# Chunks of 64 tokens instead of 128 in the gated DeltaNet heads of a hybrid decoder layer

### What is the reference?

```python
DN_CHUNK = 64
def chunk_gated_delta_rule(q, k, v, beta, g):
    ...
    g = jnp.cumsum(g, axis=-1)
    k_beta = k * beta[..., None]
    v_beta = v * beta[..., None]
    decay = jnp.exp(jnp.where(causal, g[..., :, None] - g[..., None, :], -jnp.inf))
    a_mat = jnp.einsum('bhnid,bhnjd->bhnij', k_beta, k) * decay * (1.0 - eye)
    t_mat = lax.linalg.triangular_solve(eye + a_mat, jnp.broadcast_to(eye, a_mat.shape),
                                        left_side=True, lower=True, unit_diagonal=True)
    u = jnp.einsum('bhnij,bhnjd->bhnid', t_mat, v_beta)
    w = jnp.einsum('bhnij,bhnjd->bhnid', t_mat, k_beta * jnp.exp(g)[..., None])
    attn = jnp.einsum('bhnid,bhnjd->bhnij', q, k) * decay

    def step(state, xs):
        q_c, k_c, u_c, w_c, g_c, attn_c = xs
        v_new = u_c - jnp.einsum('bhck,bhkv->bhcv', w_c, state)
        o_c = (jnp.einsum('bhck,bhkv->bhcv', q_c * jnp.exp(g_c)[..., None], state)
               + jnp.einsum('bhij,bhjv->bhiv', attn_c, v_new))
        g_last = g_c[..., -1:]
        state = (state * jnp.exp(g_last)[..., None]
                 + jnp.einsum('bhck,bhcv->bhkv', k_c * jnp.exp(g_last - g_c)[..., None], v_new))
        return state, o_c
```

### What does the change do?

The chunk length goes from 128 to 64 tokens, so the state passes through eight chunks instead of four. A block of 128 tokens then holds two chunks, and the masks keep them apart; the top level of the inversion, which joined the two halves, is left out. In the chunk loop the matmuls and VectorE's instructions work on half of the rows; `fill(2)` becomes `fill(1)` twice a chunk, and the convolution steps and weight splits are spread over eight chunks.

```diff
--- before.py
+++ after.py
@@ -34,7 +34,7 @@
 KT = D_MODEL // P
 DN_H, DIL_H, NSA_H, NSA_G = 6, 4, 6, 2
 NSA_R = NSA_H // NSA_G
-CHUNK = 128
+CHUNK = 64
 N_CHUNK = SEQ // CHUNK
 D_FF = 5632
 FT = D_FF // P
@@ -47,7 +47,7 @@
 SCALE = HD ** -0.5
 BIG = 1e30
 
-FILL_NORM, FILL_A, FILL_AT, FILL_Y, FILL_D, FILL_UW, FILL_C = 10, 2, 3, 2, 2, 3, 2
+FILL_NORM, FILL_A, FILL_AT, FILL_Y, FILL_D, FILL_UW = 10, 2, 3, 2, 2, 3
 QW = 512
 RING = 8
 AHEAD = 4
@@ -56,10 +56,10 @@
 
 C_G, C_BETA, C_GC, C_BG, C_KD = range(5)
 
-LEVELS = (2, 4, 8, 16, 32, 64)
-
-(K_ID, K_ONE, K_TRI, K_ML, K_MU, K_M1, K_M1T, K_REV) = range(8)
-K_LV = 8
+LEVELS = (2, 4, 8, 16, 32)
+
+(K_ID, K_ONE, K_TRI, K_BLK, K_ML, K_MU, K_M1, K_M1T, K_REV) = range(9)
+K_LV = 9
 N_CST = K_LV + len(LEVELS)
 
 N_SMALL = 2 * DN_H + 3 * NSA_H
@@ -467,7 +467,7 @@
                 pe.wait_ge(g_ok, 1)
                 flat = gr[:].rearrange("p h b -> p (h b)")
                 nc.tensor.matmul(W[2][:, 0:DN_H * TB], cst[:, K_TRI, :], flat, start=True, stop=True)
-                nc.tensor.matmul(W[3][:, 0:DN_H * TB], cst[:, K_ONE, :], flat, start=True, stop=True).then_inc(g_cum, 1)
+                nc.tensor.matmul(W[3][:, 0:DN_H * TB], cst[:, K_BLK, :], flat, start=True, stop=True).then_inc(g_cum, 1)
 
             def small_act(act):
                 act.wait_ge(ps_small, 1)
@@ -598,21 +598,23 @@
                 fill(FILL_UW)
 
                 for c in range(N_CHUNK):
-                    cc = slice(c * CHUNK, (c + 1) * CHUNK)
+                    b, o = c // 2, CHUNK * (c % 2)
+                    rows, cc = slice(o, o + CHUNK), slice(c * CHUNK, (c + 1) * CHUNK)
+                    cb = slice(b * P, (b + 1) * P)
                     if c == 0:
                         pe.wait_ge(uw_a, 2 * h + 2)
                         pe.wait_ge(ready_v, 2 * h + 2)
                     pe.wait_ge(s_v, (N_CHUNK + 1) * h + c + 1)
-                    nc.tensor.matmul(W[1][:, cc], B["wT"][:, cc], S[:], start=True, stop=True)\
+                    nc.tensor.matmul(W[1][rows, cb], B["wT"][:, cc], S[:], start=True, stop=True)\
                         .then_inc(v_ps, 1)
-                    nc.tensor.matmul(W[3][:, cc], B["qg"][:, cc], S[:], start=True, stop=False)
-                    fill(FILL_C)
+                    nc.tensor.matmul(W[3][rows, cb], B["qg"][:, cc], S[:], start=True, stop=False)
+                    fill(1)
                     pe.wait_ge(vn_v, N_CHUNK * h + c + 1)
-                    nc.tensor.matmul(W[2][:, 0:P], B["kdec"][:, cc], B["vn"][:, cc],
+                    nc.tensor.matmul(W[2][:, 0:P], B["kdec"][rows, cb], B["vn"][rows, cb],
                                      start=True, stop=True).then_inc(s_ps, 1)
-                    nc.tensor.matmul(W[3][:, cc], B["attnT"][:, cc], B["vn"][:, cc],
-                                     start=False, stop=True).then_inc(s_ps, 1)
-                    fill(FILL_C)
+                    nc.tensor.matmul(W[3][rows, cb], B["attnT"][rows, cc.start:cc.stop],
+                                     B["vn"][rows, cb], start=False, stop=True).then_inc(s_ps, 1)
+                    fill(1)
                 fill(1000)
                 pe.wait_ge(osc_v, h + 1)
                 for b in range(TB):
@@ -758,18 +760,20 @@
                 sp_lo(16)
                 dve.wait_ge(uw_a, 2 * h + 2)
                 for c in range(N_CHUNK):
-                    cc = slice(c * CHUNK, (c + 1) * CHUNK)
+                    b, o = c // 2, CHUNK * (c % 2)
+                    rows, cb = slice(o, o + CHUNK), slice(b * P, (b + 1) * P)
                     dve.wait_ge(v_ps, N_CHUNK * h + c + 1)
-                    nc.vector.tensor_tensor(B["vn"][:, cc], B["u"][:, cc], W[1][:, cc], ALU.subtract)\
+                    nc.vector.tensor_tensor(B["vn"][rows, cb], B["u"][rows, cb], W[1][rows, cb], ALU.subtract)\
                         .then_inc(vn_v, 1)
                     end = (c + 1) * CHUNK - 1
                     dve.wait_ge(s_v, (N_CHUNK + 1) * h + c + 1)
                     dve.wait_ge(s_ps, 2 * N_CHUNK * h + 2 * c + 1)
                     nc.vector.scalar_tensor_tensor(S[:], S[:], B["EG"][:, end:end + 1], W[2][:, 0:P],
                                                    ALU.mult, ALU.add).then_inc(s_v, 1)
-                    for _ in range(3):
+                    next(convs, None)
+                    if c % 2:
                         next(convs, None)
-                    if c in (1, 3) and splits > EARLY:
+                    if c in (3, 6) and splits > EARLY:
                         split_lo(dve, 1)
                 for _ in convs:
                     pass
@@ -1662,6 +1666,7 @@
 
 def constant_tiles():
     i, j = np.arange(P)[:, None], np.arange(P)[None, :]
+    same = i // CHUNK == j // CHUNK
 
     def level(b):
         return (i // (2 * b) == j // (2 * b)) & ((i // b) % 2 == 1) & ((j // b) % 2 == 0)
@@ -1669,9 +1674,10 @@
     out = np.zeros((P, N_CST, P), np.float32)
     out[:, K_ID] = i == j
     out[:, K_ONE] = 1
-    out[:, K_TRI] = i <= j
-    out[:, K_ML] = np.where(i > j, 0, BIG)
-    out[:, K_MU] = np.where(i <= j, 0, -BIG)
+    out[:, K_TRI] = same & (i <= j)
+    out[:, K_BLK] = same
+    out[:, K_ML] = np.where(same & (i > j), 0, BIG)
+    out[:, K_MU] = np.where(same & (i <= j), 0, -BIG)
     out[:, K_M1] = level(1)
     out[:, K_REV] = i + j == P - 1
     out[:, K_M1T] = level(1).T
```

### Where does the old version spend its time?

One profiled execution on the slowest core, in us unless ns is written; L12 is line 12 of the kernel. 1 busy time (PEld: TensorE's weight loads), 2 busy tenths in 40 slices (PEclk: granted clock), 3 DMA queues, 4 the chain that ended last, 5 costly groups with the idle time before them and its releaser, 6 DMA issues.

```text
span 2788.0 us, 33817 instructions
## 1 busy us (share of the span) xinstructions
PE 2628.1 (94%) x12024; PEld 2124.7 (76%) x12024; DVE 1315.3 (47%) x2196; ACT 874.3 (31%) x1628; POOL 77.0 (3%) x54
## 2 busy tenths in 40 slices
PE   6999989889999886998999999999999999999997
PEld 4777777777788553886888888888888888888886
DVE  5555666633244555334444444444344444444444
ACT  3433333323234333223332223232223232323223
POOL 0001111100000000000000000000000000000002
PEclk9999999999999996998999999999999999999999
DMA  6111111112235001521322222222222223222222
GB/s 239 72 65 34 60 64 64 49 65 98 76 117 208 14 38 68 204 99 57 110 101 98 97 91 91 106 94 103 91 91 91 102 95 106 91 92 103 91 94 91
DMA packets 44219, 259.34 MB, mean 93 GB/s; under 512 B 5136, under 2 KB 7056, under 8 KB 15292
## 3 DMA queue, kind: packets, MB, share of 16 engines
q1 hardware_dynamic: 44092, 257.62, 25.7%
HBM read 245.37 MB, written 12.23 MB: 92 GB/s over the span
## 4 chain that ended last, share of the span: by engine, by line
PE 52%; DVE 0%; ACT 0%; issue 0%; DVEq 0%; ACTq 0%
PE bank L221 34%; PE bank L1502 18%; ACT fin_squares L1606 0%; DVE xs L1649 0%; DVE xs L1648 0%; DVE xs L1564 0%; DVEq L1467 0%; ACT fin_rs L1609 0%; ACT L1609 0%; DVE fin_rs L1643 0%; ACTq L1605 0%; DVEq L1628 0%
## 5 line engine op out<-in xcount | busy, mean ns | idle before, releaser
L221 PE MATMUL bank<-h_hi,w_hi 128*128 128x512 f32 x2272 | 915.4, 403 | 12.2 <-DVE w_lo L182 6.9
L221 PE MATMUL bank<-h_lo,w_hi 128*128 128x512 f32 x2272 | 889.3, 391 | 0.0
L221 PE MATMUL bank<-h_hi,w_lo 128*128 128x512 f32 x2272 | 888.5, 391 | 0.0
L182 DVE TENSOR_TENSOR w_lo<-w_raw,w_hi 128x512 fp32r<-128x512 f32 x840 | 557.4, 711 | 470.5 <-ACT w_hi L173 468.9
L173 ACT ACTIVATE w_hi<-w_raw 128x512 fp32r<-128x512 f32 x840 | 489.5, 624 | 707.5 <-PE bank L1502 314.9
L221 PEld LDWEIGHTS bank<-h_hi,w_hi 128*128 128x128 f32 x2272 | 429.4, 189 | 103.0 <-issue 10.2
L221 PEld LDWEIGHTS bank<-h_lo,w_hi 128*128 128x128 f32 x2272 | 428.7, 189 | 91.8
L221 PEld LDWEIGHTS bank<-h_hi,w_lo 128*128 128x128 f32 x2272 | 429.5, 189 | 86.7 <-issue 3.2
L1502 PE MATMUL bank<-w_lo,g_hi 128*128 128x512 f32 x704 | 279.1, 396 | 0.0
L1502 PE MATMUL bank<-w_hi,g_lo 128*128 128x512 f32 x704 | 279.1, 396 | 0.0
L1502 PE MATMUL bank<-w_hi,g_hi 128*128 128x512 f32 x704 | 279.1, 396 | 0.0
(11 more groups left out here) (274 smaller groups left out, 1992.3 us busy)
## 6 DMA issues: line engine op xcount, KB each, us to landing
w_raw<-in_weights SPq DMA_DIRECT2D x210, 1024.0 KB, 4.8
xs<-in_x SPq DMA_DIRECT2D x4, 1024.0 KB, 13.6
mix_scratch<-head_out SPq DMA_DIRECT2D x16, 256.0 KB
xs<-in_x SPq DMA_DIRECT2D x1, 4096.0 KB, 17.7
out<-xs SPq DMA_DIRECT2D x4, 1024.0 KB, 6.1
nsa_tab<-toeplitz_scratch SPq DMA_DIRECT2D x1, 2688.0 KB, 11.2
xs<-bias_scratch SPq DMA_DIRECT2D x10, 256.0 KB, 5.1
toeplitz_scratch<-xs SPq DMA_DIRECT2D x10, 256.0 KB
```

What stands on the lines that cost most here:

```text
L182: nc.vector.tensor_tensor(w_lo[:, s, :], raw_quarter(dve_q), w_hi[:, s, :].bitcast(F32), ALU.subtract).then_inc(lo_done, 1)
L221: m = nc.tensor.matmul(PB[pb][:], a[:, s, k], b[:, kt, :], start=(kt == 0 and n == 0), stop=(kt == KT - 1 and n == 2))
```

### How fast was the old version?

| what | value |
|---|---|
| median of 3 runs | 2789.81 us (2789.54 to 2794.42) |
| the profiled execution: its time / its span | 2789.81 us / 2788.0 us |
| TensorE busy | 2628.1 us (94% of the span) |
| VectorE busy | 1315.3 us (47%) |
| ScalarE busy | 874.3 us (31%) |
| GpSimd busy | 77.0 us (3%) |
| mean granted TensorE clock | 0.975 |

### Faster or slower?

Change in run time: +0.9%.

The kernel with chunks of 64 tokens takes 2814.85 us (median of 4 runs, 2813.35 to 2817.74) beside 2789.68 us for the kernel before (4 runs): a ratio of 1.009, with a 95% interval of 1.0076 to 1.0104. It is slower by about 25 us, where 2795 us was forecast.

What follows compares the result with a forecast made beforehand. TensorE was taken to bound the stage: 3.8 + 2.5 - 2.7 - 2.8 = +0.8 us in each of five heads, +2 us in the last, +6 us less some VectorE slack, giving 2795 us, range 2784 to 2804 us.

Steps and rivals of the forecast that it cites:

- 3.8 us for their small matmuls: DeltaNet chunk loop: four more chunks, each 0.95 us without its filler steps, add 3.8 us a head.
- half a chunk costs as much: Chunk loop's small matmuls: the moving side stays 128 columns wide, so a 64-token chunk also takes 0.95 us without filler.
- 2.7 us a head for the level and 2.8 us of the wait for the output: Gains a head: inverse level without its moved filler, 2.7 us; later filler takes about 2.8 of the 3.4 us output wait.
- 2.5 us a head for VectorE: Chunk loop: one 0.68 us filler step covers each wait for new values, so TensorE stalls an estimated 2.5 us a head.
- +2 us net: Last head: filler for only half of its chunks, so it is charged 2 us net, an estimate.
- my own +6 us: Whole DeltaNet stage: +4 us from five heads at +0.8 us each and +2 us from the last, before unseen VectorE slack.

### Why was the prediction wrong?

The prediction was 2795 us, a little slower, in a range of 2784 to 2804 us. The kernel takes 2814.85 us, beside 2789.68 us before: slower as forecast, but by 25 us instead of 5 us, and outside the range. Even the direction was luck. With chunks of 64 tokens and the shape of the tiles left as it was, which is what the sum priced, the kernel took 0.9988 of the time before (0.9979 to 0.9998), no slower at all; what made the kernel after slower was not in the sum.

The parts show in the time of one head, taken from the transposes that end the first head to those that end the second:

| kernel | transposes start at, us | one head, us |
|---|---|---|
| before | 193.91, 275.59 | 81.7 |
| only the top level of the inversion left out, four chunks | 187.85, 263.18 | 75.3 |
| level left out, eight chunks, full tiles of 128x128 | 194.65, 275.51 | 80.9 |
| after: level left out, eight chunks, small tiles | 197.14, 282.50 | 85.4 |

So a head gains 6.4 us where the level is left out, gives back 5.5 us for the four more chunks, near the forecast 3.8 us for their small matmuls and 2.5 us of stalls, and loses another 4.5 us by the small tiles. The last two had the same granted clock in these heads, 1.00.

**The step that failed: "half a chunk costs as much" as a whole one.** The prediction priced the four small matmuls of a chunk at 0.95 us, read from chunks of 128 tokens, because the moving side stays 128 columns wide. It looked at the streaming alone and took the stationary shape for free. In the kernel after, these matmuls use tiles of 128x64, 64x128 and 64x64 between filler matmuls of 128x128, and the chunk takes 3.15 us instead of the 2.31 us of the sum (0.95 us and two filler steps of 0.68 us). The main cause of the slowdown is these changes of tile shape, five in a chunk: with the same eight chunks, filler and VectorE work but full tiles throughout, a chunk took 2.27 us and the kernel 0.9988 of the time before, while with the small tiles it is 1.009. Without any change of chunk length, only two of the four small matmuls of a chunk cut to 64 rows, the chunk went from 3.67 to 4.43 us and the kernel became 0.6% slower, though those two do half the work; about 15 of its 18 us are in the chunk loops, and most of the rest goes with a TensorE clock that stayed down for longer behind the waits for the output.

By the trace, the first weight load of a new shape starts only together with its matmul, at four of the five changes after 0.17 to 0.37 us of idle load path, where in the kernel before the load of a chunk's first small matmul starts 0.22 us ahead of it, behind the running filler matmul. The Trainium skill, "TensorEngine Tiling (Array Packing)", section "Key Properties", says: "Changing tiling mode (not just tile) drains the TensorE". The traces here fit that: at all five changes the step from matmul to matmul is longer than in the run with full tiles, by 0.10 to 0.21 us, 0.79 us together. With 0.05 us between the two matmuls of 128x64 and 0.04 us in the filler steps behind a change that makes the 0.88 us a chunk. That TensorE is empty in these gaps is not seen directly; the late loads and the longer steps are.

**The gains, "2.7 us a head for the level and 2.8 us of the wait for the output": right, with a term left out.** The level left out alone, with chunks of 128, gave a ratio of 0.9866 and ended the stage 35.8 us earlier (559.0 instead of 594.8 us), where 2.7 x 6 + 2.8 x 5 = 30 us was my sum. The wait for the output fell from 20.4 to 6.8 us in that run, and to 4.2 us, all in the last head, in the full change. What the sum left out is the clock. Behind four of the waits of the kernel before, where TensorE had just stood idle for 3.2 us, the granted clock fell (0.83 from 190 to 200 us), and the time to the next head's transposes was then 81.7 us; behind one wait the clock stayed up, and there it was 80.8 us (275.59 to 356.37 us). Against that, the run with the level left out gains 80.8 - 75.3 = 5.5 us a head, as the two terms have it; the fall of the clock adds 0.9 us in each of four heads, some 4 us of the 6 us.

**The stalls, "2.5 us a head for VectorE": a term that came to almost nothing in this kernel.** TensorE waited for the new values 1.8 us in all six heads together. Not because VectorE is quick: with full tiles the seven periods of the second head's loop span 266.96 - 248.92 = 18.0 us, where seven undisturbed ones are 7 x 2.27 = 15.9 us, so 2.1 us of stalls a head are there. In the kernel after, the chunk is so long that they are hidden behind it. That is also why undoing the small tiles gives 1.0% and not more: 8 x 0.88 = 7.0 us a head would be saved, 4.5 us are.

**The last head, "+2 us net": too low.** From the transposes before it to its own it took 79.0 us, beside 74.2 us before. It has filler for four of its eight chunks. Those with filler pay the changes of shape too; those without take 1.82 us (608.90 - 607.08), not longer than the 1.86 us of such a chunk before (588.32 - 586.46), as there the chain through VectorE sets the pace.

The sum set right, from these numbers: a chunk is 3.15 - 2.31 = 0.84 us longer than my sum had it; five heads with 8 x 0.84 = 6.7 us and the last with 4 x 0.84 = 3.4 us make 37 us on top of my own +6 us; the stalls that don't show take off 2.5 x 5 = 12 us less the 2 us that do, and the level, its wait and the clock give 6 us more than I had. That is +27 us, beside 25 us measured.

What stays open: which shapes cost something. Rows alone do (64x128 tiles between full ones), and in the kernel after columns alone do as well: the step into 128x64 is 0.33 instead of 0.23 us, the step out of it 0.32 instead of 0.14 us. But not every narrower tile does. Elsewhere in the kernel before, a stream of filler goes over to tiles of 30 columns, and another to tiles of 62:

```profile
75.03 0.39 PE L221 MATMUL bank<-h_lo,w_hi 128*128 128x512 f32 x1
75.25 0.40 PE L454 MATMUL bank<-h_hi,small_hi 128*30 128x512 f32 x1
...
859.75 0.40 PE L221 MATMUL bank<-h_lo,w_hi 128*128 128x512 f32 x1
859.99 0.40 PE L1248 MATMUL bank<-w_hi,cmp_blocks 128*62 128x256 f32 x2
```

```profile
75.03 0.11 PEld L454 LDWEIGHTS bank<-h_hi,small_hi 128*30 128x30 f32 x1
859.76 0.37 PEld L1248 LDWEIGHTS bank<-w_hi,cmp_blocks 128*62 128x62 f32 x2
```

These steps are 0.22 and 0.24 us, as between two filler matmuls, and the loads start 0.22 and 0.23 us ahead of their matmuls. What tells these tiles from those of 64 columns was not tried.

### What carries over to other kernels?

Price a small matmul that stands among large ones by its stationary shape too, not by its moving columns alone: cutting it to 64 rows or columns saved no streaming here and cost 0.1 to 0.2 us at each change into and out of the shape. Look at the weight loads to see whether a shape is one that costs: tiles of 30 and 62 columns didn't. Where a smaller chunk or block interleaves with filler, try to keep the stationary tile at the filler's shape, or to group the matmuls of one shape; a version that does so and still computes the reference was not made here. And take the parts of a change apart: the level left out by itself was worth 1.3%, and the shorter chunks, by which the arithmetic can do without it, cost more than that, about as much for their number (5.5 us a head) as for their tiles (4.5 us a head).

### What did the runs show of the hardware?

I had not expected that a matmul with half the contraction could cost more than the full one: in the kernel before, two matmuls a chunk cut from 128 to 64 rows took the time to 1.0062 of what it was, with about 0.4 us a chunk at the first of them alone. Nor had I expected that the loss would show as busy time: from full to small tiles the span grew by 26.2 us (2785.3 to 2811.5 us) and TensorE's busy time by 28.8 us (2634.4 to 2663.2 us), with the same number of matmuls. The ends of pipelined matmuls are modelled in the profile, so its waits of TensorE show none of these gaps; the distance from one matmul's start to the next, and the load path idle for "issue", do.
